# A hybrid attention and GLA layer: where the gate rows, the key copies and the first small weights are made

## The diff under test

- The gate rows of the first own 512 tokens move from behind the fourth step into it, and those of the next two groups from behind the outputs of steps j = 3 and 7 to behind their key projection; VectorE's parts move with them.
- The norm gain comes as one row and is spread over the partitions by two fp32 products with ones; before, 128 copies of it were loaded (0.5 MB).
- The gate weights come as [128, 64]; VectorE splits them into three bf16 parts, and six small DMAs place these in rows. Before, 0.25 MB of copies was loaded and VectorE worked on [128, 512].
- The first gate rows are formed tile by tile. ScalarE has an operation ahead of the first tile.
- The weights of the GLA projections come from arrays laid out so that each partition reads whole stretches.
- The copies of the halo keys (`key_rows`) go from VectorE to ScalarE.

```diff
-        self.ng_d = din("ng", [128, D], F32)
+        self.ng_d = din("ng", [1, D], F32)
...
-        self.w2_d = din("w2rep", [128, 512], F32)
-        self.parts_d = din("parts", [128, 3], F32)
+        self.w2_d = din("w2", [128, 64], F32)
         self.gb_d = din("gbT", [128, 4], F32)
+        self.wgl_d = din("wgl", [128, 8, 16], F32)
+        self.wkg_d = din("wkg", [128, 4, 8, 128], F32)
+        self.wqg_d = din("wqg", [128, 8, 512], F32)
+        self.wvg_d = din("wvg", [128, 8, 1024], F32)
...
+        self.w2f = late[:, 0, 0:128].bitcast(F32)
+        self.w2p = late[:, 0, 128:320].rearrange("p (k n) -> p k n", k=3)
+        self.ngrow = vg.rearrange("p a b -> p (a b)").bitcast(F32)[0:1, :]
+        self.ones = am.rearrange("p a b -> p (a b)").bitcast(F32)[0:1, 0:128]
...
+    sp.dma_start(out=m.ngrow, in_=m.ng_d).then_inc(s["ng_in"], 16)
     x_load(0)
+    sp.dma_start(out=m.w2f, in_=m.w2_d).then_inc(s["w2_in"], 16)
     sp.dma_start(out=m.ident, in_=m.cbf_d[:, 0:128]).then_inc(s["cbf_in"], 16)
-    sp.dma_start(out=m.ngb, in_=m.ng_d).then_inc(s["ngb_in"], 16)
     x_load(1)
     x_load(2)
-    for dst, src in ((m.w2rep, m.w2_d), (m.parts, m.parts_d), (m.gbT, m.gb_d)):
-        sp.dma_start(out=dst, in_=src).then_inc(s["w2_in"], 16)
     x_load(3)
+    sp.dma_start(out=m.gbT, in_=m.gb_d).then_inc(s["gb_in"], 16)
+
+    sp.wait_ge(s["w2zero"], 1)
+    for row, part in ((0, 0), (16, 1), (32, 2), (64, 0), (80, 1), (96, 0)):
+        sp.wait_ge(s["w2part"], (1, 3, 4)[part])
+        sp.dma_start(out=m.w2s[row:row + 16, :].rearrange("r (k n) -> r k n", n=64), in_=m.w2p[:, part, :]).then_inc(
+            s["w2s_in"], 16)
...
+    def norm_gain():
+        pe.wait_ge(s["ones"], 1)
+        pe.wait_ge(s["ng_in"], 16)
+        for k in range(2):
+            pe.matmul(m.banks[k], lhsT=m.ones, rhs=m.ngrow[:, 512 * k:512 * k + 512], start=True, stop=True).then_inc(
+                s["ng_ps"], 1)
...
+    def first_gate_rows(t):
+
+        pe.wait_ge(s["hT"], t + 1)
+        for c in range(8):
+            mm = pe.matmul(m.banks[4][:, t * 128:(t + 1) * 128], lhsT=m.Wglr[:, c, :], rhs=m.hT_of(t)[:, c, :],
+                           start=(c == 0), stop=(c == 7), skip_group_check=True)
+        if t == 3:
+            mm.then_inc(s["glr_ps"], 1)
...
-    for t in X_STEPS[0]:
+    norm_gain()
+    pe.wait_ge(s["cbf_in"], 16)
+    x_transposes(0)
+    pe.wait_ge(s["wglr"], 1)
+    for t in range(1, 4):
         x_transposes(t)
-    pe.wait_ge(s["wglr"], 1)
-    gate_rows(0, m.banks[4])
+        first_gate_rows(t - 1)
+    first_gate_rows(3)
+    pe.wait_ge(s["ngb"], 2)
     k_proj(0)
-    pe.wait_ge(s["w2part"], 7)
+    pe.wait_ge(s["w2s_in"], 96)
     logits(0)
...
         halo_rows(2 * x + 1)
+        if x == 3:
+            gate_rows(5, m.banks[2])
         if x >= 1:
             q_proj(u)
         halo_state(2 * x)
     halo_state(7)
-    gate_rows(5, m.banks[2])
...
             k_proj(u)
+        if j < 8 and j % 4 == 3:
+            gate_rows(6 + j // 4, m.banks[2])
         if j == 12:
             pe.wait_ge(s["w1_in"], 96)
             pe.wait_ge(s["qtT"], 16)
@@ -873,8 +908,6 @@
         outputs(j)
         if j < 12:
             q_proj(u)
-        if j < 8 and j % 4 == 3:
-            gate_rows(6 + j // 4, m.banks[2])
...
+    def key_rows(u):
+        tv = m.bankb[(2, 5)[u % 2]][:, 0:512].rearrange("p (i t) -> p i t", t=128)
+        act.wait_ge(s["kt_ps"], u + 1)
+        act.activation(out=m.kd4[u // 4][:, :, (u % 4) * 128:(u % 4 + 1) * 128], in_=tv, func=AF.Copy).then_inc(s["ktk"], 1)
+
+    act.wait_ge(s["g_zero"], 2)
+    act.activation(out=m.nr[4], in_=m.nr[0], func=AF.Square).then_inc(s["x_warm"], 1)
+    stats(0)
+    act.wait_ge(s["ng_ps"], 1)
+    act.activation(out=m.ngb[:, 0:512], in_=m.banks[0], func=AF.Copy).then_inc(s["ngb"], 1)
+    for t in range(1, 4):
         stats(t)
     gate_rows(0, m.banks[4])
     gate(0)
@@ -1155,6 +1198,8 @@
         gate(u + 1)
         if u % 4 == 2:
             gate_rows(u // 4 + 1, m.banks[4])
+        if u >= 1:
+            key_rows(u - 1)
...
+        if x == 0:
+            key_rows(15)
         halo_rows(2 * x)
         halo_rows(2 * x + 1)
+        if x == 3:
+            gate_rows(5, m.banks[2])
         for t in X_STEPS[18 + x]:
             stats(t)
     for half in range(2):
         act.wait_ge(s["s_ps"], 8)
         act.wait_ge(s["u0"], half + 1)
         act.activation(out=m.Sb[1][:, half * 512:(half + 1) * 512], in_=m.banks[4 + half], func=AF.Copy).then_inc(s["sb0"], 1)
-    gate_rows(5, m.banks[2])
...
+        high, mid, low = (m.w2p[:, k, :] for k in range(3))
+        v.wait_ge(s["w2_in"], 16)
+        v.tensor_copy(out=high, in_=m.w2f).then_inc(s["w2part"], 1)
         v.wait_ge(s["w2part"], 1)
-        v.tensor_tensor(out=m.ef[0], in0=m.w2rep, in1=high, op=ALU.subtract).then_inc(s["w2part"], 1)
+        v.tensor_tensor(out=m.w2f, in0=m.w2f, in1=high, op=ALU.subtract).then_inc(s["w2part"], 1)
         v.wait_ge(s["w2part"], 2)
-        v.tensor_copy(out=mid, in_=m.ef[0]).then_inc(s["w2part"], 1)
+        v.tensor_copy(out=mid, in_=m.w2f).then_inc(s["w2part"], 1)
         v.wait_ge(s["w2part"], 3)
-        v.tensor_tensor(out=m.ef[1], in0=m.ef[0], in1=mid, op=ALU.subtract).then_inc(s["w2part"], 1)
-        v.tensor_scalar(out=m.w2s, in0=high, scalar1=m.parts[:, 0:1], scalar2=None, op0=ALU.mult).then_inc(s["w2part"], 1)
-        v.wait_ge(s["w2part"], 5)
-        v.scalar_tensor_tensor(out=m.w2s, in0=mid, scalar=m.parts[:, 1:2], in1=m.w2s, op0=ALU.mult, op1=ALU.add).then_inc(
-            s["w2part"], 1)
-        v.wait_ge(s["w2part"], 6)
-        v.scalar_tensor_tensor(out=m.w2s, in0=m.ef[1], scalar=m.parts[:, 2:3], in1=m.w2s, op0=ALU.mult, op1=ALU.add).then_inc(
-            s["w2part"], 1)
+        v.tensor_tensor(out=low, in0=m.w2f, in1=mid, op=ALU.subtract).then_inc(s["w2part"], 1)
 
     def gate_parts(g, bank):
 
 
-        rest = m.w2rep
-        if g == 0:
-            v.wait_ge(s["w2part"], 7)
+        rest = m.glrest
...
-    v.wait_ge(s["ngb_in"], 16)
+    v.wait_ge(s["wgl_in"], 16)
+    v.tensor_copy(out=m.Wglr.rearrange("p c (r n) -> p c r n", n=16),
+                  in_=m.Wgl.unsqueeze(2).to_broadcast([128, 8, 8, 16])).then_inc(s["wglr"], 1)
+    v.wait_ge(s["ng_ps"], 2)
+    v.tensor_copy(out=m.ngb[:, 512:1024], in_=m.banks[1]).then_inc(s["ngb"], 1)
+    v.wait_ge(s["ngb"], 2)
     normalise(0)
+    weight_parts()
     normalise(1)
     rows(0)
     normalise(2)
     rows(1)
-    v.wait_ge(s["wgl_in"], 16)
-    v.tensor_copy(out=m.Wglr.rearrange("p c (r n) -> p c r n", n=16),
-                  in_=m.Wgl.unsqueeze(2).to_broadcast([128, 8, 8, 16])).then_inc(s["wglr"], 1)
     normalise(3)
     rows(2)
     rows(3)
-    weight_parts()
+    v.wait_ge(s["gb_in"], 16)
+    v.tensor_scalar(out=m.negb, in0=m.gbT, scalar1=-1.0, scalar2=None, op0=ALU.mult).then_inc(s["negb"], 1)
...
-        if u >= 1:
-            key_rows(u - 1)
...
-            key_rows(15)
         if x >= 1:
             keys(u)
         queries(u)
+        if x == 3:
+            gate_parts(5, m.banks[2])
...
-        if j < 12 and j % 4 == 0:
-            gate_parts(5 + j // 4, m.banks[2])
...
+        if j < 8 and j % 4 == 3:
+            gate_parts(6 + j // 4, m.banks[2])
...
-    pool.dma_start(out=m.Wgl, in_=columns(m, 0, 8, C_GLR, 16)).then_inc(s["wgl_in"], 16)
+    pool.dma_start(out=m.Wgl, in_=m.wgl_d).then_inc(s["wgl_in"], 16)
     pool.wait_ge(s["x_in1"], 16)
-    pool.dma_start(out=m.Wkg[:, :, 0:128], in_=columns(m, 0, 8, C_KG, 128)).then_inc(s["wk_in0"], 16)
-    pool.dma_start(out=m.Wkg[:, :, 128:512], in_=columns(m, 0, 8, C_KG + 128, 384)).then_inc(s["wk_in1"], 16)
+    pool.dma_start(out=m.Wkg[:, 0], in_=m.wkg_d[:, 0]).then_inc(s["wk_in0"], 16)
+    pool.dma_start(out=m.Wkg[:, 1:4], in_=m.wkg_d[:, 1:4]).then_inc(s["wk_in1"], 16)
     for k in range(2):
         pool.wait_ge(s["k_ps"], 2 * k + 1)
-        pool.dma_start(out=m.Wqg[:, 4 * k:4 * k + 4, :], in_=columns(m, 4 * k, 4 * k + 4, C_QG, 512)).then_inc(s["wq_in"], 16)
+        pool.dma_start(out=m.Wqg[:, 4 * k:4 * k + 4, :], in_=m.wqg_d[:, 4 * k:4 * k + 4, :]).then_inc(s["wq_in"], 16)
     for k in range(4):
         pool.wait_ge(s["k_ps"], 2 * k + 5)
-        c, col = 4 * (k % 2), 512 * (k // 2)
-        pool.dma_start(out=m.Wvg[:, c:c + 4, col:col + 512], in_=columns(m, c, c + 4, C_VG + col, 512)).then_inc(s["wv_in"], 16)
+        pool.dma_start(out=m.Wvg[:, 2 * k:2 * k + 2, :], in_=m.wvg_d[:, 2 * k:2 * k + 2, :]).then_inc(s["wv_in"], 16)
```

More of the change, by code:

```diff
@@ L184, in sbuf @@
         self.gnb = self.alloc("gnb", [128, 256], F32)
-        self.w2rep = self.alloc("w2rep", [128, 512], F32)
-        self.parts = self.alloc("parts", [128, 3], F32)
+        self.glrest = self.alloc("glrest", [128, 512], F32)
         self.gbT = self.alloc("gbT", [128, 4], F32)
@@ L233, in sbuf_gla @@
         second = self.wbuf[1].rearrange("p c n -> p (c n)")
-        self.Wkg = second[:, 0:4096].rearrange("p (c n) -> p c n", c=8)
```

(27 more changed lines are left out.)

## The program it belongs to

```python
h = rmsnorm(x) * g
qa, ka, va, za, qg, kg, vg, glr, zg, gate_a, gate_b = split(h @ W_in)
logit = glr @ w_g2 + b_g                 # glr: 16 columns; w_g2: 16 x 512
lg = log_sigmoid(logit) / 16             # per head (4) and key column (128)
# per chunk: o = (q * exp(cum)) @ state + causal(q, k, decay) @ v
#            state = exp(last) * state + (k * exp(last - cum)).T @ v
y_b = (head_rmsnorm(o) * g_norm * silu(zg)) @ W_projB
# y_a: branch A, dilated window attention over qa, ka, va, then
x = x + (sigmoid(gate_a) * y_a + sigmoid(gate_b) * y_b) @ W_out
x = x + (p @ W_ple) * sigmoid(rmsnorm(x) * g_ple @ W_ple_gate)
```

## Where the time went without the edit

| | us |
|---|---|
| median of 3 runs | 1190.08 (1187.94 to 1196.11) |
| the profiled execution | 1194.12 |
| its span on the slowest core (2) | 1192.5 |
| spans of the other cores | 1175.9 to 1189.1 |
| busy: TensorE, VectorE, ScalarE, GpSimd | 1071.0, 684.4, 563.4, 141.6 |

### One profiled run, no edit

The page is one execution under the profiler, slowest core; times in us unless marked ns, Lnnn a source line. Parts: engine busy times, 40 slices in busy tenths (PEclk is TensorE's granted clock), DMA queues, the critical chain, the costliest instruction groups (busy, mean ns, idle before and its releaser), DMA issues.

```text
span 1192.5 us, 23503 instructions; the slowest of 8 cores (1175.9 to 1192.5 us)
## 1 busy us (share of the span) xinstructions
PE 1071.0 (90%) x6929; PEld 563.0 (47%) x7052; DVE 684.4 (57%) x1335; ACT 563.4 (47%) x1311; POOL 141.6 (12%) x179
## 2 busy tenths in 40 slices
PE   3666989889769999989999899989999999999997
PEld 1332444444446666645555455534444444444443
DVE  4897247666855666655566667633333333347765
ACT  2775447656535666655666556533322112224322
POOL 1000015444510000000000000200002111000011
PEclk9898999899989999999999999989999999999999
DMA  9676539611046322355524787791217855019633
GB/s 205 147 161 125 101 62 171 108 50 42 28 71 106 65 46 55 54 84 86 82 50 85 117 136 134 111 151 32 36 71 79 105 65 67 1 32 226 150 124 124
DMA packets 202940, 111.69 MB, mean 94 GB/s; under 512 B 165696, under 2 KB 190656, under 8 KB 202816
## 3 DMA queue, kind: packets, MB, share of 16 engines
q1 hardware_dynamic: 148352, 67.67, 27.8%
q0 software_dynamic: 54464, 42.51, 23.3%
HBM read 91.11 MB, written 16.84 MB: 91 GB/s over the span
## 4 chain that ended last, share of the span: by engine, by line
PE 61%; DVE 12%; DMA 9%; ACT 9%; issue 8%; SPq 1%; DVEq 1%; ACTq 1%; POOL 0%; POOLq 0%
PE bank L545 13%; PE bank L930 9%; PE bank L890 7%; DMA kqT<-kqn 6%; PE bank L925 5%; PE bank L947 5%; PE bank L966 5%; PE bank L764 3%; PE bank L741 2%; PE bank L923 2%; PE bank L705 2%; DMA nat<-scr 2%; DVE ssq L1312 1%; ACT PT L1055 1%; PE bank L560 1%
## 5 line engine op out<-in xcount | busy, mean ns | idle before, releaser
L545 PE MATMUL bank<-wbuf,hTo 128*128 128x512 bf16 x1111 | 260.5, 382 | 6.0 <-issue 4.4
L545 PEld LDWEIGHTS bank<-wbuf,hTo 128*128 128x128 bf16 x1152 | 129.2, 119 | 100.6 <-issue 3.8
L930 PE MATMUL bank<-hTo,wfc 128*128 128x512 bf16 x496 | 117.5, 379 | 0.8
L1055 ACT ACTIVATE PT<-bank 128x512 bf16<-128x512 f32 x192 | 104.4, 598 | 25.0 <-PE bank L580 24.1
L1211 ACT ACTIVATE sg<-bank 128x512 f32<-128x512 f32 x64 | 38.2, 597 | 152.0 <-PE bank L930 152.0
L1312 DVE TENSOR_REDUCE ssq<-sqs 128x8 f32<-128x512 f32 x117 | 79.7, 681 | 23.4 <-ACT sqs L1044 22.2
L1002 ACT ACTIVATE rs<-ssq 128x8 f32<-128x8 f32 x117 | 24.4, 209 | 134.0 <-DVE ssq L1312 133.6
L890 PE MATMUL bank<-hTo,wbuf 128*128 128x512 bf16 x374 | 84.5, 386 | 1.0 <-issue 0.6
L545 PE MATMUL bank<-wbuf,hTh 128*128 128x512 bf16 x316 | 79.1, 393 | 4.3 <-issue 3.7
L1325 DVE TENSOR_TENSOR tr<-bank,rs 128x128 f32<-128x128 f32 x117 | 34.1, 292 | 79.8 <-ACT rs L1004 79.8
L930 PEld LDWEIGHTS bank<-hTo,wfc 128*128 128x128 bf16 x512 | 50.1, 98 | 60.4
(11 more groups left out here) (209 smaller groups left out, 1937.6 us busy)
## 6 DMA issues: line engine op xcount, KB each, us to landing
wbuf<-w_in POOLq DMA_DIRECT2D x26, 512.0 KB, 7.5
xt<-xs SPq DMA_DIRECT2D x18, 512.0 KB, 5.0
xr<-xs SPq DMA_DIRECT2D x16, 512.0 KB, 4.7
out<-of POOLq DMA_DIRECT2D x16, 512.0 KB, 2.9
scr<-ost SPq DMA_DIRECT2D x32, 130.0 KB, 1.8
nat<-scr SPq DMA_DIRECT2D x32, 130.0 KB, 3.5
ubst<-xs SPq DMA_DIRECT2D x8, 512.0 KB, 5.3
scru<-ubb POOLq DMA_DIRECT2D x16, 256.0 KB, 2.4
```

The costliest lines, as they stand in the source:

```text
L545: mm = pe.matmul(m.banks[tile % 4], lhsT=m.hsrc(b.L0, 128, b.d, c), rhs=W[:, c, :], start=(c == 0), stop=(c == 7))
L930: mm = pe.matmul(B[2 * p + 1], lhsT=wt[:, goff + c, :], rhs=m.hTo[:, c, tok], start=(c == 0), stop=(c == 7))
L1055: act.activation(out=m.PT[e % 4], in_=m.banks[4 + which], func=AF.Exp, scale=0.125).then_inc(s["ex"], 1)
```

## Forecast, written ahead of the run

In the first 300 us short chains through VectorE, ScalarE and small loads bound the kernel, later TensorE. Start 5, halo units -1 and gate rows 7 give 11 us: 1190 - 11 = 1179 us, 8 in 10 between 1171 and 1187.

## On the chip

The kernel now needs 1.5% less time.

| | before | changed |
|---|---|---|
| median, us | 1191.57 (4 runs) | 1173.75 (4 runs, 1173.35 to 1175.89) |
| ratio, 95% interval | | 0.9848 [0.9818, 0.9878] |
| spans of the cores in the profiled execution, us | 1175.9 to 1192.5 | 1159.8 to 1172.0 |

The change gains 17.8 us, 1.5%. The forecast was 1179 us, 11 less than before, and the range (1171 to 1187) holds the result.

What follows compares the result with a forecast made beforehand.

Steps and rivals of the forecast that it cites:

- The start: Up to the first gate logits: 0.75 MB fewer queued and shorter weight parts bring them from 28.52 to 23-24 us, 5 us gained.
- The 0.75 MB: Gain and gate weights queued before the fourth x tile: taking 3 to 4 us of queue, their removal brings it that much earlier.
- key projection of 3.6 us at half clock: At the start, the first key projection on TensorE remains the last thing before the first logits.
- The halo units: Sixteen key copies move to ScalarE, 9.6 us in all; it becomes the limit nearly as much as VectorE was, 1 us lost.
- The rival that ScalarE would lose 19 us: In-order ScalarE adds 1.2 us to each of 16 halo units, exceeding other gains of 12 us: 1197 us; no separate chance given.
- The gate rows: Before logits, three TensorE waits for VectorE's parts, 10.4 us, go when rows move a step earlier; net 7 us gained.
- the cost of moving these rows at 0.6 us: Fourth step: its gate rows come out of a gap ahead of the values, costing some 0.6 us.
- carries to the end: After the first 300 us the kernel is TensorE-bound, 90% busy over the span, so the 11 us gain stays to the end.

## Afterwards

### Why the forecast held, and where its steps missed

The change made the kernel 17.8 us faster, 1191.57 to 1173.75 us (ratio 0.9848, 0.9818 to 0.9878). The cause is two of its parts, the new start and the moved gate rows. With the whole old start put back (gain and gate weights loaded as copies and split at full width, the first gate rows in one piece, no early operation on ScalarE) and all else as changed, the kernel took 0.9% or about 10.7 us more (1187.19 us; ratio to before 0.9938 instead of 0.9848). With only the moves of the gate rows undone it took 1180.6 us, 6.9 more, or 8.1 by the ratios (0.9916). Together that is the whole gain, within the noise. That the start is the larger of the two isn't clear of noise by the ratios (0.9894 to 0.9982 and 0.9883 to 0.9949); in the traces the last operation came 9.2 us later with the old start and 5.7 later with the old rows (means over the cores).

The forecast, 1179 us, named both as terms of its sum but gave a change within 1% the larger chance (0.51); it was 1.5%. Point by point:

- **The start, 5 us forecast,** because 0.75 MB leave the queue ahead of the tiles and VectorE's split of the gate weights gets short. The first gate logits came 4.7 us earlier, 23.7 instead of 28.4 us (ScalarE's exp of them, medians over the cores). The size was right, and so was the split: with only the gate weights put back as full copies, VectorE worked on them until 23.04 us, and the logits fell back by 2.4 us. Three details were wrong. The 0.75 MB were counted as 3 to 4 us: the fourth tile was read 2.7 us earlier (13.15 instead of 15.85, medians), and with 0.5 MB put back 1.2 us later again, but the logits only 0.3 us. The forecast expected a key projection of 3.6 us at half clock to be last. In the kernel before it was the gate rows that took 3.57 us and the key projection 2.02; made tile by tile, the rows kept TensorE at work, and seven products of the projection took 1.68 us. What was last, on seven of the eight cores, were the six DMAs of 16 KB that place the gate weights: on core 6 the parts were ready at 22.01 us and the logits began at 22.99. And the forecast passed over the load of 16 gate columns, which landed after 12.7 to 15.0 us before, not awaited, and after 3.8 to 4.7 with the new layout. With the old layout in the changed order it landed after 12.5 us on two cores, which waited for it and had their first logits at 28.5 and 28.7 us, and the kernel took 1177.79 us.

  The Trainium skill, "DMA: Bandwidth & Descriptors", section "Anatomy of one DMA — SWDGE (gpsimd) path", has a fixed part of about 2.0 us for one DMA issued from GpSimd. The load of the 16 gate columns, 32 KB, is issued from GpSimd and took 3.8 us at least, with tiles in flight; the measurement decides here. The six DMAs come from SyncE and took 8.2 us from issue to landing on core 6, 8.1 to 9.7 over the cores (medians of the six).

- **The halo units (0 to 15), 1 us lost by the forecast,** because the key copies would make ScalarE the limit by nearly as much as VectorE had been. The logits of unit 16 gained 2.5 us on those of unit 0 (83.8 to 81.3 us). The step that failed is that limit: between these two marks VectorE was busy 70.5 us before and 66.5 after, ScalarE 57.4 and 63.7, so ScalarE stayed below what VectorE had and still has. The forecast's own figures said as much: 21.8 us of ScalarE and 4 of copies are less than VectorE's 27.3. Where the 2.5 us come from stays open. With the copies back on VectorE the stretch took 82.7 us, and variants with the copies on ScalarE took 81.1 to 83.2, so the gain isn't shown to be the copies'. The rival that ScalarE would lose 19 us had no part in it.

- **The gate rows, 7 us forecast,** because TensorE would no longer wait for VectorE's parts. Undoing the moves cost 5.5 us between units 16 and 31 (178.1 against 172.6 us). TensorE's waits for the parts, 10.4 us in three, fell to 1.0 as forecast, and each of the two later groups gained about 4 us. The term was mis-sized at the first group: the forecast put the cost of moving these rows at 0.6 us, and the lead fell by 2.7 us there. The rows themselves, some 1.9 us on TensorE, had filled a gap and now stand ahead of it, and VectorE's three operations on them, 2.0 us, now stand ahead of the copies of the state. On core 6 TensorE was idle for 5.5 us ahead of the values, before 1.5, and ran them in 5.15 us instead of 3.61, at a granted clock of 0.56 in the first 3 us.

- **That the lead "carries to the end".** It did, and grew: 12.1 us at the end of the first stage became 18.7 us at the last operation, in code that the change doesn't touch. The forecast had nothing for this. All of it arises in the attention, before about 780 us: from the end of the first stage to there TensorE waited 22.6 us instead of 26.9 (for transposed keys 4.1 instead of 7.3) and was busy 433.9 instead of 436.5, at a granted clock of 0.993 instead of 0.985. The loads of attention weights landed in 5.9 us instead of 6.85 in the same stretch; that they hold up the keys isn't tested. Behind the first stage the kernel before took 860.8 us and the changed one 854.7. With the rows, the key copies, the weights' layout or the gain put back it took 851.8 to 855.2. The addresses aren't the reason: shifted back by 64 bytes the changed kernel took 853.2 us there, and the kernel before without its shift 859.3. With the whole old start it took 859.0, so most of the later gain hangs on the start. With the gate weights alone put back it took 856.4 and with a start held back by 13 us 856.7, too near to the others to tell. By what mechanism stays open: the scatter of the cores' arrival doesn't explain it, and the time of arrival and the place of the input arrays in memory aren't excluded as parts.

The sum of the three terms was 11 us and the first stage gained 12.1; in it -1 against 2.5 and 7 against 5 nearly cancelled, which is luck. The gain came out 6.8 us larger than forecast (17.8 against 11), and the later gain, 6.6 us in the traces, is that difference.

### What to carry to other kernels

When operations are moved ahead to close a wait, look on every engine at what stands behind them in order: the gate parts closed 10.4 us of waits but delayed two state copies, and gave a third of the gain back there. In this start of some 25 us the small loads were on paths of their own, and what counted was their landing time with others in flight (8 us for 16 KB, 12.5 us for 16 columns in short rows on the cores that waited for them). And a gain measured in the stage that was changed is only part of the answer: compare marks through the whole program, several cores and several kernels, before a late difference is given to a cause.

### What the runs showed of the hardware

- The load of 16 gate columns in short rows (16 fp32 numbers each, 32 KB as landed) took 12.7 to 15.0 us to land in the kernel before, and in the changed kernel with that layout 12.5 us on two cores and 5.1 to 7.3 on six; from a contiguous array it took 3.8 to 4.7 us in the changed kernel.
- Six DMAs of 16 KB issued from SyncE took 8.1 to 9.7 us from issue to landing (medians of the six, over the cores) with tiles in flight.
- Code that was the same took 859.0 to 860.8 us behind the first stage with the old start, and 851.8 to 856.7 with all or most of the new one; loads of 512 KB landed in 6.65 to 6.85 us with the old start and 5.8 to 6.2 otherwise (medians over the cores, one profiled execution of each kernel).
- The kernel before with all large tiles moved down by 64 bytes, onto multiples of 128, took the same time (0.9998, 0.9974 to 1.0023).
- After 5.5 us of idle time TensorE's next 3 us had a granted clock of 0.56, near its lower level, and 16 products took 5.15 us instead of 3.61.
